# One layer of gated token mixers on eight cores: gates and the branch sum in the own banks' layout, the last output blocks with exchanged operands, sixteen raw slots

## The chip, the cores and the metric

The kernel runs on all 8 cores of one Trainium2 chip. The metric is the device time of the slowest core, in microseconds (us). PE is TensorE, DVE VectorE, ACT ScalarE, POOL GpSimd, SP SyncE, whose queue issues all DMAs.

## The reference

One decoder layer for 256 tokens of width 1024, in float32. Three token mixers run in parallel, and each is gated and projected:

```
proj = rms_norm(x) @ w_in            # q, k, v, gates and merge gates of all mixers
y_a = rms_norm(gla(q, k, v, decay)) * silu(gla_gate)
y_b = nsa(q, kv, sigmoid(nsa_g)) * silu(nsa_gate)
y_m = memory_attention(q, rms_norm(mem) @ w_mem_kv) * silu(mem_gate)
z = einsum('bscw,cwd->bscd', stack(y_a, y_b, y_m), w_branch)
out = x + sum(sigmoid(merge) * z, over the three) @ w_out
```

gla is linear attention with a decay per channel (4 heads), nsa is sparse attention (16 heads; compressed, selected and window keys), and memory attention reads 256 memory tokens (4 heads).

## The kernel before

Every core computes the output of its own 32 tokens (TO) and, of all 256 tokens, the keys and values that it needs. It therefore reads all weights: `STREAM` lists 148 pieces ("ticks") of mostly 512 KB, that is 128 partitions by 1024 floats, in the order in which SP issues them and PE consumes them. The pieces of one product are a job: mga, mgb, mgm (merge gates), gg, ng, mg (gates; gg and ng have 16 and 48 further columns), gqk, gv, nq, mq (queries, keys, values), kv0 to kv2 and mk0, mk1 (keys of all tokens), cmp0, cmp1 (compression), mv, za, zb, zm (the branches), out. `raw` holds 15 slots, each as wide as the widest piece; SP waits before piece n until piece n-15 has been used (`weights`, L514).

A job on the core's own tokens is an OWN job. Its tokens are the stationary operand (128x32), the weights move, and four products of 256 columns fill the four quadrants of partitions of one of two own banks (`own_part`, L702): token q*32+s on the partitions, 256 of the 1024 channels on the columns. `own_copy` (ACT, L1014) copies the bank to `stage`, and `fold` (PE, L727) turns it with two transposes into the other layout, channels on the partitions, in a ring of three banks. From there ACT makes the sigmoids (`gate_exp`), DVE the gates (`gate_out`), the branches (`gv_out`, `mv_out`, `yb_out`), the branch sum (`mix`: one product for za, a product and an addition for zm and zb) and the last addition of x (`final`, L1459). A job on all tokens is a WIDE job: ACT and DVE split each weight block in two parts (`hi` L1021, `lo` L1250), and PE makes three products of them (L653 to L655, L660 to L663).

The order on each engine is written out by hand in `ORDER`: `*n` stands for the next n pieces, the names are steps. In it SP's queue is

```
x.0 xo vectors *1 x.1 *3 rope *12 sums *1 mask *12 gla *18 mem *101
```

`gla` is nine small loads, `mem` the memory tokens (1 MB). `mem` waits for the last rope steps (`kv_rope`, `q_rope`, DVE L1217, L1219), since it overwrites their tables. A rope step in its turn waits for the finishing step two before it on POOL (`q_finish`, L1527), and `q_finish` for `q_rstd` on ACT. `decay` (PE, L774) makes the decay sums, `att` (L806) and `mixed` (L950) are products of attention, `cmp_fold` (L817) adds two halves of a compression job.

At the end come eight out pieces, own_copy, fold, `final`, and the store of 128 KB.

Of the kernel before, what the change touches and what calls it, by code (L numbers as in the profile page):

```python
# [76 lines left out]
def read_stream(text):  # L77

    pieces = []
    for job, count in (run.split("*") for run in text.split()):  # L80
# [7 lines left out]
PIECES = {j: JOB[j][4] for j in JOB}  # L88
FIRST = {j: TICKS.index((j, 0)) for j in JOB}
END = {j: TICKS.index((j, PIECES[j] - 1)) + 1 for j in JOB}  # L90

# [4 lines left out]
OWN = sorted((j for j in JOB if j[:2] not in ("kv", "mk")), key=lambda j: FIRST[j])  # L96
WIDE = sorted((j for j in JOB if j[:2] in ("kv", "mk") or j == "gqk"), key=lambda j: FIRST[j])
STAGED = [j for j in OWN if j != "nq"]

RAW_SLOTS, SPLIT_SLOTS, STAGES = 15, 3, 2  # L100
SPLIT = [(tick, d) for tick, (job, _) in enumerate(TICKS) if job in WIDE for d in range(JOB[job][3])]

# [3 lines left out]
        x.0 xo vectors *1 x.1 *3 rope *12 sums *1 mask *12 gla *18 mem *101  # L106
""",
    "pe": """
        xt_turn.2 xt_turn.1 xt_turn.3 *1 xt_turn.0 *10 vc_turn.1 *6 vc_turn.0 *1 fold.mga k_turn.0.1 *4 k_turn.0.0
        *5 fold.gg k_turn.1.0 alpha.0 *1 alpha.1 *1 k_turn.1.1 *8 decay.0 decay.1 decay.2 q_turn *1 k_turn.2.0 *1  # L110
        decay.3 k_turn.2.1 *1 s.0 s.1 *1 s.2 p_turn.0 *2 s.3 pv.0 p_turn.1 p_turn.2 *4 pv.1 *5 pv.2 fold.gqk *1
        p_turn.3 *2 cmp_fold.0 *2 own_att.0 kc *2 own_att.1 *2 cs att *5 mixed.a.1 *1 cmp_fold.1 *2 fold.ng cs_turn
        mixed.a.0 *1 vc *1 mt_turn.0 o_cmp *1 pv.3 mt_turn.1 *1 mt_turn.3 *3 mt_turn.2 *3 yb_turn *7 fold.mq *5
        fold.mgb *7 mk_sum ms *5 mp_turn mixed.m.0 *2 mixed.m.1 fold.gv *2 fold.mgm *6 fold.mg *7 fold.mv *10
        fold.za *9 fold.zb *1 fold.zm *8 fold.out
""",
    "act": """
        x_stat.0 x_stat.1 hi xt_hi.2 xt_hi.3 xt_hi.1 hi xt_hi.0 hi hi hi hi hi hi sincos kv_square.0.1
        kv_square.0.0 hi kv_rstd.0.0 hi hi vc_turned.1 own_copy.mga hi vc_turned.0 kv_rstd.0.1 hi lr_out hi
        gate_exp.mga hi hi kv_square.1.0 kv_square.1.1 own_copy.gg kv_rstd.1.0 hi gate_exp.gg k_turned.1.0  # L120
        kv_rstd.1.1 hi hi hi k_turned.1.1 hi hi q_square hi alpha_log.1 hi alpha_log.0 kv_square.2.0 kv_rstd.2.0
        kv_square.2.1 hi decay_exp.0 decay_exp.1 q_rstd k_turned.2.0 decay_exp.2 kv_rstd.2.1 q_turned decay_exp.3
        k_turned.2.1 s_exp.0 hi hi s_exp.1 hi own_copy.cmp0 s_exp.2 s_exp.3 hi mem_square.0 hi hi hi own_copy.gqk
        gq_out cmp_gelu.0 own_copy.cmp1 cs_exp gates_exp own_copy.ng mem_square.1 mem_rstd cmp_gelu.1 gate_exp.ng hi mt_hi.0
        mt_hi.3 own_copy.mgb own_copy.mq mt_hi.1 mt_hi.2 hi hi hi hi hi hi hi hi hi mk_square.0 hi hi
        hi hi hi own_copy.mgm gate_exp.mgb hi mk_square.1 mk_rstd ms_exp own_copy.gv own_copy.mg own_copy.mv
        gate_exp.mg own_copy.za gate_exp.mgm own_copy.zb own_copy.zm own_copy.out
# [9 lines left out]
        gate_out.mg mv_out mix.a mix.m mix.b final  # L137
""",
    "pool": """
        rope_tables kv_finish.0.1 kv_finish.0.0 cmp_blocks.0 kv_finish.1.0 kv_finish.1.1 q_finish kv_finish.2.0  # L140
        kv_finish.2.1 cmp_blocks.1 level_q level_k
""",
}
# [67 lines left out]
def layer(nc, io):  # L211
    ring_bank, ring_before = ring_plan()
    ctx = ExitStack()
    with ctx:
# [352 lines left out]
        def _(pe):  # L567
# [51 lines left out]
            def inputs_ready(job, s):  # L619
# [8 lines left out]
                if s:  # L628
                    return
# [1064 lines left out]
```

## Time and profile before

| what | value |
|---|---|
| median of the 2 runs | 281.02 us (280.68 to 281.36) |
| the profiled execution | 278.88 us |
| its span, slowest core (core 3) | 277.1 us |
| granted clock of TensorE, mean of core 3 | 0.893 |
| busy PE, DVE, ACT, POOL | 224.9, 86.7, 90.8, 34.8 us |
| bytes moved | 81.73 MB |

The span goes from the first to the last instruction; the execution's time has some 1.8 us around it. Busy time is the union of an engine's instructions. The clock is the share of 2.4 GHz that was granted; its two levels are 0.5 and 1.0. The DMA share is the mean busy share of the core's 16 DMA engines. All rows below are of core 3 if they don't say otherwise.

### The profile page before, as it was taken

To read this page: it belongs to the slowest core of one execution; us is meant where nothing else is said; L and a number is where in the kernel's file an instruction comes from. 1 tells how busy PE (TensorE), PEld (TensorE's weight loads), DVE (VectorE), ACT (ScalarE), POOL (GpSimd) and SP (SyncE) were. 2 spreads that over 40 slices of the span, in tenths; PEclk is the share of its full clock that TensorE was granted. 3 is DMA by queue.
4 is the path that set the end of the run, shared out by engine and by line. 5 is a ranking of instruction groups with operands and counts; after the bars stand their busy time and mean duration, and the time that the engine had idled before them with its cause. 6 is when DMAs were issued, how large, how long until landed. Compare 5 with 4: busy or idle time off the path is not lost.

```text
span 277.1 us, 4776 instructions; the slowest of 8 cores (272.1 to 277.1 us)
## 1 busy us (share of the span) xinstructions
PE 224.9 (81%) x1941; PEld 140.3 (51%) x1941; DVE 86.7 (31%) x177; ACT 90.8 (33%) x208; POOL 34.8 (13%) x51
## 2 busy tenths in 40 slices
PE   0179969887999999999999876989975984677763
PEld 0147737552576467786776534967853741111120
DVE  1363343165356125512431364543321101000020
ACT  2563544237257344500253245441422002200100
POOL 4000260474101480001200000000000000000000
PEclk9998999998699999999979979999997799555559
DMA  6999999999999799999999999999999999999981
GB/s 174 299 187 319 333 321 308 308 294 234 306 297 308 275 287 308 306 304 321 294 316 337 271 333 261 337 313 300 322 262 348 305 309 344 341 337 343 310 280 46
DMA packets 30488, 81.73 MB, mean 295 GB/s; under 512 B 4491, under 2 KB 9442, under 8 KB 30467
## 3 DMA queue, kind: packets, MB, share of 16 engines
q1 hardware_dynamic: 30467, 81.44, 94.2%
q8 instruction: 15, 0.25, 0.3%
q14 instruction: 6, 0.05, 0.1%
HBM read 81.29 MB, written 0.13 MB: 294 GB/s over the span
## 4 chain that ended last, share of the span: by engine, by line
PE 53%; DMA 25%; ACT 8%; DVE 6%; POOL 3%; issue 3%; SPq 1%; ACTq 0%; POOLq 0%; DVEq 0%
PE ps L702 11%; DMA raw<-in_w_branch 11%; DMA raw<-in_w_out 7%; PE ps L660 5%; DMA raw<-in_w_mem_kv 5%; PE ps L662 4%; PE ps L663 4%; PE ps L653 4%; PE ps L584 3%; PE ps L654 3%; PE ps L655 3%; PE ps L690 3%; DMA xtok<-in_x 3%; PE ps L950 2%; DVE wlo L1250 2%
## 5 line engine op out<-in xcount | busy, mean ns | idle before, releaser
L1250 DVE TENSOR_TENSOR wlo<-raw,whi 128x512 fp32r<-128x512 f32 x48 | 35.1, 741 | 41.3 <-ACT whi L1021 41.3
L702 PE MATMUL ps<-raw,xon 128*32 128x256 f32 x576 | 45.5, 418 | 2.4 <-ACT stage L980 2.4
L1021 ACT CAST whi<-raw 128x512 fp32r<-128x512 f32 x48 | 29.2, 619 | 48.2 <-PE ps L663 18.8
L660 PE MATMUL ps<-xth,whi 128*128 128x256 f32 x96 | 28.5, 297 | 3.1 <-issue 1.6
L662 PE MATMUL ps<-xtl,whi 128*128 128x256 f32 x96 | 27.1, 282 | 0.0
L663 PE MATMUL ps<-xth,wlo 128*128 128x256 f32 x96 | 27.1, 282 | 0.0
L653 PE MATMUL ps<-whi,xth 128*128 128x512 f32 x48 | 21.6, 449 | 5.8 <-DVE wlo L1250 3.5
L1014 ACT COPY stage<-ps 128x256 f32<-128x256 f32 x13 | 4.9, 375 | 61.9 <-PE ps L702 61.9
L702 PEld LDWEIGHTS ps<-raw,xon 128*32 128x32 f32 x576 | 15.9, 116 | 17.1 <-issue 8.9
L660 PEld LDWEIGHTS ps<-xth,whi 128*128 128x128 f32 x96 | 18.3, 190 | 8.7 <-issue 8.3
L654 PE MATMUL ps<-wlo,xth 128*128 128x512 f32 x48 | 20.0, 416 | 0.0
L655 PE MATMUL ps<-whi,xtl 128*128 128x512 f32 x48 | 19.9, 415 | 0.0
L662 PEld LDWEIGHTS ps<-xtl,whi 128*128 128x128 f32 x96 | 18.3, 191 | 0.0
L663 PEld LDWEIGHTS ps<-xth,wlo 128*128 128x128 f32 x96 | 18.3, 191 | 0.0
L653 PEld LDWEIGHTS ps<-whi,xth 128*128 128x128 f32 x48 | 9.9, 206 | 13.2 <-issue 5.5
L979 ACT ACT_TABLE_LOAD x6 | 7.7, 1283 | 14.4 <-PE ps L817 9.3
L1558 POOL TENSOR_TENSOR share_b<-share_c,vect 64x480 f32<-64x480 f32 x8 | 11.4, 1427 | 5.8 <-DVE share_c L1244 5.3
L702 PE MATMUL ps<-raw,branch_b 128*32 128x256 f32 x64 | 8.6, 633 | 4.2 <-DMA raw<-in_w_branch 4.1
L655 PEld LDWEIGHTS ps<-whi,xtl 128*128 128x128 f32 x48 | 9.8, 204 | 2.4
L654 PEld LDWEIGHTS ps<-wlo,xth 128*128 128x128 f32 x48 | 9.9, 206 | 1.7
L702 PE MATMUL ps<-raw,branch_m 128*32 128x256 f32 x64 | 8.6, 633 | 1.9 <-DMA raw<-in_w_branch 1.8
L1255 DVE SCALAR_TENSOR_TENSOR xtl<-ps,vect,xth 128x256 fp32r<-128x256 f32 x16 | 6.9, 478 | 9.1 <-ACT xth L980 9.1
(226 smaller groups left out, 301.1 us busy)
## 6 DMA issues: line engine op xcount, KB each, us to landing
raw<-in_w_in SPq DMA_DIRECT2D x76, 512.0 KB, 12.7
raw<-in_w_branch SPq DMA_DIRECT2D x24, 512.0 KB, 15.2
raw<-in_w_mem_kv SPq DMA_DIRECT2D x16, 512.0 KB, 14.8
raw<-in_w_in SPq DMA_DIRECT2D x8, 536.0 KB, 13.6
raw<-in_w_in SPq DMA_DIRECT2D x8, 520.0 KB, 13.3
raw<-in_w_out SPq DMA_DIRECT2D x8, 512.0 KB, 18.6
raw<-in_w_cmp_k SPq DMA_DIRECT2D x4, 512.0 KB, 13.4
raw<-in_w_cmp_v SPq DMA_DIRECT2D x4, 512.0 KB, 14.1
```

Of the source, the lines that this page charges most:

```text
L584: ins = pe.transpose(bank[0:m, n * k:(n + 1) * k], src, ident[0:k, 0:k])
L653: pe.matmul(o, xth[:, k, own], hi, start=start, stop=False)
L654: pe.matmul(o, xth[:, k, own], lo, start=False, stop=False)
L655: ins = pe.matmul(o, xtl[:, k, own], hi, start=False, stop=stop)
L660: pe.matmul(o, hi[:, c], xth[:, k, :], start=start and m % 2 == 0, stop=False, skip_group_check=True)
L662: pe.matmul(o, hi[:, c], xtl[:, k, :], start=False, stop=False, skip_group_check=True)
L663: ins = pe.matmul(o, lo[:, c], xth[:, k, :], start=False, stop=stop, skip_group_check=True)
L690: ins = pe.matmul(own_bank(job)[u * GN:(u + 1) * GN, 0:CHID], blocks[:, int(job[3]), k, :, :].rearrange("p g n -> p (g n)"), w[:, d, :], s ...
L702: ins = pe.matmul(o, own_x(job, k, q), cols, start=start, stop=stop, skip_group_check=True)
L1021: act.copy(hi_part(tick, d), unsplit(tick, d)).then_inc(hi_done.sem, 1)
L1250: tt(lo_part(tick, d), unsplit(tick, d), hi_part(tick, d).bitcast(F32), ALU.subtract).then_inc(lo_done.sem, 1)
L1558: tt(dst, src, pe_, ALU.add).then_inc(cmp_blocks_done.sem, 1)
```

## The change

Gates and branch sum stay in the own banks' layout. `gate_exp` reads the own bank instead of a folded one, `gate_out` multiplies in the own bank's layout, and the new step `gated` puts the gate on gv and mv before they are turned (for gv with the factor of its norm, from the new `gv_stat`). The ng gate is applied in `o_out`. `mix` sums the three branches in the own layout, and one `fold.z` turns the sum, which ACT copies out (`acc_out`). So the folds of mga, gg, ng, mgb, mgm, mg, za, zb and zm and their own copies are gone; the own bank of such a job is free for the job after next only when the gate, the gated value or the mix has been read.

The last two of the eight 128-row blocks of w_out come as four pieces ("end") of 256 KB, each of one block and half of the columns. The weights are now the stationary operand (128x128) and `acc` moves (32 columns), so the result has the layout of the output at once. Before them `out_fold` adds the turned sum of the first six blocks into the same two banks (the wide ones). `final` and the store are in two halves.

`raw` is one run of 16384 floats per partition in which the pieces are laid one behind the other; SP waits for the readers of what a piece overwrites. That makes 16 plain pieces, 15 where gg or ng pieces lie. The orders of the stream and of all engines are new.

```diff
+        "zm": ("w_branch", 0, D, 1, 8), "out": ("w_out", 0, D, 1, 6), "end": ("w_out", 0, NCOL, 1, 4)}
 STREAM = """
-    mga*2 kv0*2 gg*1 kv0*2 gg*1 mga*2 gg*1 mga*4 kv1*2 gg*5 kv1*2 nq*4 kv2*1 nq*1 kv2*1 nq*3 kv2*2 cmp0*4 gqk*4
-    cmp1*1 gqk*3 cmp1*1 gqk*1 ng*2 cmp1*1 ng*1 cmp1*1 ng*3 mq*1 ng*2 mq*5 mgb*2 mq*2 mgb*6 gv*3 mk0*1 mgm*1 mk0*2
-    gv*2 mk0*1 mgm*1 mk1*1 mgm*4 mk1*1 gv*1 mgm*2 mk1*2 gv*2 mg*7 mv*1 mg*1 mv*4 za*1 mv*1 za*1 mv*1 za*2 mv*1 za*4
-    zm*1 zb*2 zm*2 zb*1 zm*1 zb*3 zm*1 zb*1 zm*1 zb*1 zm*2 out*8
+    mga*3 kv0*2 mga*1 kv0*1 gg*1 mga*2 kv0*1 mga*1 gg*3 mga*1 kv1*1 gg*1 kv1*1 nq*1 gg*3 kv1*2 nq*4 kv2*1 nq*2
+    kv2*1 nq*1 cmp0*1 kv2*1 cmp0*1 kv2*1 cmp0*2 gqk*1 cmp1*3 gqk*5 cmp1*1 gqk*2 ng*8 mq*3 mgb*3 mq*1 mgb*1 mq*2
+    mgb*1 mq*1 mgb*2 mq*1 mgb*1 mgm*2 gv*1 mgm*2 mk0*2 mgm*1 mk0*2 mgm*1 gv*4 mgm*1 gv*1 mk1*1 mgm*1 mk1*3 gv*1
+    mg*2 gv*1 mg*4 za*1 mg*2 mv*7 za*2 mv*1 za*5 zm*4 zb*1 zm*1 zb*3 zm*1 zb*2 zm*1 zb*2 zm*1 out*6 end*4
-RAW_SLOTS, SPLIT_SLOTS, STAGES = 15, 3, 2
+RAW_FLOATS, SPLIT_SLOTS, STAGES = 16384, 3, 2
 "sp":
-        x.0 xo vectors *1 x.1 *3 rope *12 sums *1 mask *12 gla *18 mem *101
+        vectors xo x.0 *1 x.1 *5 rope *14 gla *5 mask *9 sums *14 mem *102
 "pe":
-        ... *5 mp_turn mixed.m.0 *2 mixed.m.1 fold.gv *2 fold.mgm *6 fold.mg *7 fold.mv *10
-        fold.za *9 fold.zb *1 fold.zm *8 fold.out
+        ... *3 mp_turn mixed.m.0 mixed.m.1 fold.gv *18 fold.mv *16 fold.z *6 fold.out *4
 "act":
-        kv_square.2.1 hi decay_exp.0 decay_exp.1 q_rstd k_turned.2.0 ...
-        ... own_copy.mgm gate_exp.mgb hi mk_square.1 mk_rstd ms_exp own_copy.gv own_copy.mg own_copy.mv
-        gate_exp.mg own_copy.za gate_exp.mgm own_copy.zb own_copy.zm own_copy.out
+        q_square hi q_rstd kv_square.2.1 kv_square.2.0 kv_rstd.2.0 decay_exp.0 hi ...
+        ... mk_square.1 mk_rstd ms_exp gv_stat gate_exp.mg acc_out own_copy.out
 "dve":
-        ... gv_out mixed_gain.m.1 mixed_gain.m.0 gate_out.mg mv_out mix.a mix.m mix.b final
+        ... gated.gv mixed_gain.m.1 mixed_gain.m.0 gv_out gate_out.mg gated.mv mix.a mv_out mix.b mix.m final.0 final.1
@@ def own_bank_free(job)
+                elif old in MERGES:
+                    pe.wait_ge(gate_read_done.sem, gate_read_done.of(old))
+                elif old in GATES:
+                    pe.wait_ge(gate_out_done.sem, gate_out_done.of(old))
+                elif old in ("gv", "mv"):
+                    pe.wait_ge(gated_done.sem, gated_done.of(old))
+                elif old[0] == "z":
+                    pe.wait_ge(mix_done.sem, mix_done.of(old[1]))
+            def end_part(tick):
+                pe.wait_ge(raw_sem(tick), raw_value(tick))
+                k, half = PIECES["out"] + TICKS[tick][1] // 2, TICKS[tick][1] % 2
+                for c in range(HB):
+                    ins = pe.matmul(out_half(half)[:, c, :], raw_piece(tick)[:, 0, c * P:(c + 1) * P], acc[:, k, :],
+                                    start=False, stop=(k == KB - 1), skip_group_check=True)
+                ins.then_inc(piece_done.sem, 1)
+            def out_fold():
+                wide_banks_free("out")
+                pe.wait_ge(own_copy_done.sem, own_copy_done.of("out"))
+                for half in range(2):
+                    columns = ident[:, half * 2 * TO:(half + 1) * 2 * TO].rearrange("p (q s) -> p q s", q=2)
+                    bank = out_half(half).rearrange("p (q i) s -> p i q s", i=2)
+                    for i in range(2):
+                        pe.matmul(bank[:, i], staged("out")[:, i * P:(i + 1) * P], columns, start=(i == 0), stop=False,
+                                  skip_group_check=True)
             def gate_exp(job):
-                act.wait_ge(fold_done.sem, fold_done.of(job))
...
+                act.wait_ge(*job_end(job))
+                dst = merge[job[2]][:, :] if job in MERGES else gate[GATE_OF[job[0]]]
+                f(dst, own_bank(job)[:, 0:QW], ACT.Exp, scale=-1.0).then_inc(gate_read_done.sem, 1)
+                act.wait_ge(gate_read_done.sem, gate_read_done.of(job))
                 sigmoid_of_exp(dst).then_inc(gate_exp_done.sem, 1)
             def mix(c):
-                dve.wait_ge(fold_done.sem, fold_done.of(f"z{c}"))
+                dve.wait_ge(*job_end(f"z{c}"))
...
+                settled(tt(merge[c][:, :], src, merge[c][:, :], ALU.mult))
                 dve.wait_ge(mix_done.sem, mix_done.of(c) - 1)
+                tt(mtmp[:, :], mtmp[:, :], merge[c][:, :], ALU.add).then_inc(mix_done.sem, 1)
+            def final(half):
+                dve.wait_ge(piece_done.sem, piece_done.of(NTICK - 2 + half))
+                own = slice(HB * half, HB * half + HB)
+                tt(result[:, own, :], out_half(half), xot[:, own, :], ALU.add).then_inc(final_done.sem, 1)
```

## Rows read from the trace of the kernel before

**Rows 1.** The page's slices of the span, DMA line, and its line of bytes.

```profile
DMA  6999999999999799999999999999999999999981
...
HBM read 81.29 MB, written 0.13 MB: 294 GB/s over the span
```

**Rows 2.** Spans and clocks of the slowest and the fastest core.

```profile
core 3: 277.1 us, clock 0.893
...
core 7: 272.1 us, clock 0.901
```

**Rows 3.** Windows: length, PE, PEld, DVE, ACT, POOL busy (instructions), clock, DMA share, GB/s.

```profile
60.00:70.00 10.00, 8.28 (x50) 3.49 (x48) 5.35 (x13) 5.50 (x16) 5.96 (x7) 0.88 0.92 243
...
90.00:100.00 10.00, 9.36 (x55) 5.32 (x54) 1.01 (x4) 3.52 (x10) 6.28 (x7) 1.00 0.85 298
...
110.00:150.00 40.00, 39.71 (x469) 29.05 (x467) 11.99 (x23) 10.75 (x27) 3.08 (x2) 0.96 0.98 310
230.00:260.00 30.00, 20.56 (x160) 4.23 (x156) 1.28 (x3) 3.45 (x9) 0.00 (x0) 0.58 1.00 337
```

**Rows 4.** Waits of SyncE: us in total, times, longest.

```profile
SPq L514 <- PE ps L702: 93.5, 64, 6.5
```

**Rows 5.** DMA issues of the page: count, KB each, median us to landing.

```profile
raw<-in_w_in SPq DMA_DIRECT2D x76, 512.0 KB, 12.7
```

**Rows 6.** Timeline of SyncE: start, us, engine, line, operation.

```profile
47.67 4.59 SPq L541 DMA_DIRECT2D w<-in_w_cmp_k  x2
...
61.16 4.48 SPq L514 DMA_DIRECT2D raw<-in_w_in  x7
...
81.08 2.08 SPq L514 DMA_DIRECT2D raw<-in_w_in  x2
94.00 0.38 SPq L556 DMA_DIRECT2D share_m<-in_mem  x1
```

**Rows 7.** A window of 2 us, columns as in rows 3.

```profile
94.00:96.00 2.00, 2.00 (x18) 0.97 (x14) 0.00 (x0) 0.75 (x3) 1.34 (x2) 1.00 0.31 100
```

**Rows 8.** The chain of waits around the last kv2 piece: start, us, what.

```profile
86.38 1.01 PE ps L690 x8
87.39 0.95 PE ps L774 x2
...
89.11 0.95 PE ps L774 x2
```

**Rows 9.** Timeline around the last rope step, POOL and DVE.

```profile
92.08 1.04 POOL L1527 TENSOR_TENSOR share_k<-rope_a,rsq 128x512 f32<-128x512 f32 x1 [7.97 <-ACT rsq L980]
...
93.16 0.42 DVE L1217 TENSOR_TENSOR rope_a<-ps,share_m 128x256 f32<-128x256 f32 x1 [2.96 <-POOL share_k L1527]
```

**Rows 10.** Timeline of the tail; out of the last column: idle before, and its releaser.

```profile
270.43 0.64 PE L702 MATMUL ps<-raw,acc 128*32 128x256 f32 x8 [0.64 <-DMA raw<-in_w_out]
...
272.92 0.64 PE L702 MATMUL ps<-raw,acc 128*32 128x256 f32 x8 [0.60 <-DMA raw<-in_w_out]
...
273.62 0.37 ACT L1014 COPY stage<-ps 128x256 f32<-128x256 f32 x1 [11.13 <-PE ps L702]
...
274.05 0.44 PE L727 MATMUL ps<-ident,stage 128*128 128x128 f32 x2 [0.49 <-ACT stage L1014]
274.52 0.42 DVE L1459 TENSOR_TENSOR result<-ps,xot 128x256 f32<-128x256 f32 x1 [9.35 <-PE ps L727]
```

**Rows 11.** Windows of the tail, columns as in rows 3.

```profile
266.00:268.00 2.00, 2.00 (x24) 1.09 (x20) 0.00 (x0) 0.00 (x0) 0.00 (x0) 0.50 0.89 279
...
270.00:272.00 2.00, 0.96 (x16) 0.32 (x16) 0.00 (x0) 0.00 (x0) 0.00 (x0) 1.00 0.24 98
```

**Rows 12.** The chain of waits: products of cmp_fold, att and mixed.m.0.

```profile
133.03 0.59 PE ps L817 x4
...
139.97 0.89 PE ps L806 x8
...
213.29 3.78 PE ps L950 x16
```

More of the change, by code:

```diff
@@ L95 @@
 GATE_OF = {"g": "a", "n": "b", "m": "m"}
[L96 removed]
+OWN = sorted((j for j in JOB if j[:2] not in ("kv", "mk") and j != "end"), key=lambda j: FIRST[j])
 WIDE = sorted((j for j in JOB if j[:2] in ("kv", "mk") or j == "gqk"), key=lambda j: FIRST[j])
[L98 to L101 removed]
+STAGED = [j for j in OWN if j in ("gqk", "cmp0", "cmp1", "mq", "out")]
@@ new lines, with jobs_of, place_pieces @@
+RAW_FLOATS, SPLIT_SLOTS, STAGES = 16384, 3, 2
+def jobs_of(tick, kind):
+    return [job for job in JOBS_OF[TICKS[tick][0]] if job in kind]
+def place_pieces():
+    places, readers, waited = [], [], {"own": -1, "wide": -1}
+    at = 0
+    for tick, (load, _) in enumerate(TICKS):
+        size = LOAD[load][2] * LOAD[load][3]
+        at = 0 if at + size > RAW_FLOATS else at
+        mine = []
+        for name, kind in (("own", OWN + ["end"]), ("wide", WIDE)):
+            over = [n for n, (first, end) in enumerate(places) if first < at + size and at < end and jobs_of(n, kind)]
+            if over and over[-1] > waited[name]:
+                waited[name] = over[-1]
+                mine.append((name, over[-1]))
+        places.append((at, at + size))
+        readers.append((mine, waited["own"]))
+        at += size
+    return [first for first, _ in places], [r for r, _ in readers], max(n - w for n, (_, w) in enumerate(readers))
@@ L111 @@
[L111 to L114, printed above, removed]
-        fold.za *9 fold.zb *1 fold.zm *8 fold.out
+        *2 xt_turn.3 xt_turn.2 xt_turn.1 xt_turn.0 *13 vc_turn.1 vc_turn.0 *4 k_turn.0.1 *2 k_turn.0.0 *8
@@ new lines @@
+        k_turn.1.0 alpha.0 alpha.1 *4 k_turn.1.1 *5 decay.0 *1 decay.1 decay.2 *1 k_turn.2.0 q_turn decay.3
+        k_turn.2.1 *1 s.0 *1 s.1 *2 p_turn.0 *1 s.3 p_turn.1 *1 s.2 *4 pv.0 *3 p_turn.2 *1 cmp_fold.0 *1 fold.gqk
+        *1 pv.1 *3 p_turn.3 pv.2 *1 kc own_att.0 *2 own_att.1 cs cmp_fold.1 *2 att *3 pv.3 *1 mixed.a.1 *1
+        mixed.a.0 vc *1 cs_turn *2 o_cmp mt_turn.0 *3 mt_turn.3 *2 mt_turn.2 mt_turn.1 *4 yb_turn *17 fold.mq *1
+        mk_sum *4 ms *3 mp_turn mixed.m.0 mixed.m.1 fold.gv *18 fold.mv *16 fold.z *6 fold.out *4
@@ L340, in signal @@
         def signal(engine, step, per=1):
-            return Signal(sem(f"{step}_done"), keys_of(engine, step), per)
+            return Signal(sem(f"{step}_done"), [k for k in keys_of(engine, step) if (step, k) != ("fold", ("out",))], per)
         def once(name, keys=((),)):
             return Signal(sem(f"{name}_done"), list(keys))
-        piece_done = Signal(sem("piece_done"), [(n,) for n in range(NTICK) if TICKS[n][0] in OWN])
+        piece_done = Signal(sem("piece_done"), [(n,) for n in range(NTICK) if jobs_of(n, OWN + ["end"])])
         wide_done = Signal(sem("wide_done"), SPLIT)
```

308 lines of the change are left out of this document (163 added, 145 removed).

## The prediction

> **What bounds the kernel now.** I read the page's row of DMA shares first, then the cores, then the windows, SyncE's waits and the tail. The share of the 16 DMA engines is 0.9 or more in all but four of the 40 slices, and 81.3 MB come from HBM [rows 1]. All cores read the same weights; the slowest takes 277.1 us, the fastest 272.1 us [rows 2]. In 110:150 the queue is 0.98 busy at 310 GB/s, and in 230:260, where PE is busy for only 20.6 of 30 us, 1.00 at 337 GB/s [rows 3]. So the stream of 148 weight pieces sets the time, and neither PE, ScalarE nor VectorE does. SyncE does wait 93.5 us for PE to free slots [rows 4], but a piece lands 12.7 us (median) after its issue [rows 5] and moves in about 1.7 us (524 kB at 310 GB/s): six to eight are in flight while SyncE waits, and the engines don't run dry. What is left to win lies where they do.
>
> There are three such places. (a) The small loads of the step gla hold SyncE from 47.67 to 61.16 us [rows 6]; no weight piece is issued, and 60:70 has share 0.92 and 243 GB/s [rows 3]. (b) The memory load waits in SyncE's queue for the last rope step and goes at 94.00, with the two pieces from 81.08 on as the last before it [rows 6]; 94:96 is 0.31 busy [rows 7], 90:100 0.85 [rows 3], 1.5 us lost. (c) The tail: the last piece releases PE at 272.92, and copy, turn, addition and store carry the span to 277.1, 4.2 us [rows 10]. The engines end unevenly: the share is 0.89 in 266:268 and 0.24 in 270:272 [rows 11], so the last landing is that of the engine furthest behind.
>
> **The change, part by part.** The sum is made against the profiled execution, 278.88 us (span 277.1), and scaled to the median of the two runs shown, 281.02.
>
> *Gates and branch sum in the own banks.* Net of the branch sum's own copy and turn, eight copies of ScalarE (0.37 us each, as the last one) and eight turns of PE (0.44 us at full clock) go [rows 10]: some 3 us of either engine, under a full DMA queue all along. I count 0; bounds 0 and -0.5, if PE frees slots earlier in the middle. What is added are waits. A bank is now held until the gate is done: the first mv piece follows the last mg piece directly and shares its bank, so PE stands through three ScalarE operations and one multiplication of about 0.42 us each (the size of the final addition, rows 10), 1.7 to 2 us; the first za piece waits for fold and gv_out, 1 us more. Behind them are queued only weight pieces, for which SyncE waits. Cover: six pieces or so in flight, 10 us. Without that cover they would cost 3 us. After the last branch piece the chain to the first output piece gets shorter by a copy, a turn and an addition, but PE then waits for the output pieces anyway: 0.
>
> *The new order of the stream.* Bytes are equal. The gla step moves from behind 29 pieces to behind 20; it keeps SyncE as long, and the queue in front of it is as full: 0, bounds +0.5 and -0.8 (all of the lost share of 60:70). The memory load goes behind 48 pieces, not 47, and the rope step that it waits for comes earlier. Before, PE is done with the last kv2 piece at 86.38; rope starts only at 93.16, since it waits for GpSimd's q_finish (92.08), and that for q_rstd, which stands behind two decay exponentials on ScalarE [rows 8, 9]. Now q_rstd stands ahead of them. The new chain: 86.38, plus two cmp0 pieces that PE now takes first (2 x 1.01), less two folds (2 x 0.44), gives 87.5; one decay step, 1.72 (87.39 to 89.11); its exponential and one split, three operations between 0.42 us (rows 10) and 1.04 us (the GpSimd row), I take 2.0 together; rope 1.2: 92.4 instead of 94.0 [rows 8 to 10]. With one more piece issued before and 1.6 us less to wait, about four pieces are in flight instead of two. That closes most of the 1.5 us: I take -1.2, bounds 0 and -1.5; if the chain comes 2 us later than reckoned, it closes nothing.
>
> *Sixteen slots.* 65,536 bytes a partition hold 16 plain pieces, 15 where the wider gg and ng pieces lie. One piece more in flight is worth little if the engines are busy: 110:150 stands at 0.98, so at most 0.8 us; I take -0.3, bounds 0 and -0.8 [rows 3].
>
> *The start.* vectors and x_own go ahead of x.0, whose issue comes some 0.9 us later, and with it the chain to the first turned piece; the rope loads go behind two more pieces. The share of the first slice is 0.6 and then 0.9 [rows 1]. Small transfers in front leave engines idle for part of that time: +0.4, bounds 0 and +0.9.
>
> *The tail.* Output pieces land 1.25 us apart (270.43 and, two pieces later, 272.92). Before, from the last release: 0.64 + 0.37 + 0.44 + 0.42 us and the gaps, end of the addition at 274.94 [rows 10]. Now out.5, the sixth piece, starts at 270.43 and is done at 271.07; copy 0.5 with gaps: 271.6; out_fold, four products with 64 columns, 0.59 [rows 12] and some 0.15 of drain: 272.3. Each end half is four products with 128x128 weights and 32 moving columns; the nearest rows are those of att, eight in 0.89, thus 0.45 a half. The first three are done at 273.65, the last at 274.2 with its drain; the addition on half the columns, 0.3: 274.6. So -0.35, and the smaller store gives another 0.1: -0.45. It was PE waiting for DMA; it is now PE that is late by 1.3 us. The price turns on TensorE's clock: mixed.m.0, with 128x128 weights, took 3.78 us for 16 at the half clock (0.236 each), against 0.147 each for cmp_fold [rows 12]. At half clock the sixteen products of the halves are 3.8 us, out.5 1.1 and the fold 1.25: end of the addition 277.4, +2.5.
>
> Here a page speaks against the change. The 512 KB pieces land 1.25 us apart, while each took more than 12 us from issue, so their latencies overlap, and four halves of 256 KB need not cost more than two pieces. The Trainium skill, DMA: Bandwidth & Descriptors, section on the anatomy of one DMA, fits about 2.0 us plus the bytes at 436 GB/s for each transfer (measured on another issuing path); if nothing overlapped, two transfers more would add 4 us. By that rule the tail would be longer; the spacing speaks against it.
>
> Sum: -1.2 - 0.3 + 0.4 - 0.45 = -1.55. Profiled 277.3; times 281.02/278.88: **279.5 us**, 0.5% faster.
>
> **Rivals.** (1) *The bandwidth is shared and the gaps are already used.* The idle time of one core is bandwidth for another; the cores fall idle at the same place, so only part of it is refilled. For it: the rate rises when a core's queue is full and PE quiet (337), and sinks elsewhere at equal share (310) [rows 3]. Then the mem gap gives nothing: +0.4 - 0.45, 281.0 us. The Trainium skill, HBM Reference, section Specifications, says that the two cores of a domain share its bandwidth, some 358 GB/s each; 337 lies just below it, and by that rule this rival would hold in full. (2) *Slower: the tail at half clock.* Place: the six output pieces and the four halves; price +2.5 - 1.1 = +1.4, 282.4 us. It decides if TensorE isn't granted 2.4 GHz by about 269 us. Before, the clock was at the half level in 266:268 and full in 270:272 [rows 11], after PE had worked four output pieces without a pause; now the output starts 1 us earlier, on fewer landed pieces, with a gap sooner. (3) *Both gaps close.* 2.2 us of bytes at (a) (67 GB/s missing for 10 us, at 310), 1.5 at (b), 0.8 from the slots, 0.45 at the tail: -4.9, 276.1 us. Against it: gla is as long as before. (4) *The cores' spread closes too*: the slowest comes as the fastest, 5.0 us lower [rows 2]: 274.5 us. (5) *A new wait drains the queue*: the mg to mv wait and the wait of mgm's bank for a copy that stands behind a split of a piece still to land; more than 10 us of standing PE before it costs anything, then one for one, 287 us or more.
>
> **From these the numbers.** Forecast 0.40, (1) 0.20, (2) 0.17, (3) 0.13, (4) 0.05, (5) 0.05. The range takes in (1) to (3) and the spread of each term: 274.8 to 283.6 us; the forecast's own is 278 to 281. Two per cent, about what can be told from no change, is 5.6 us: faster than 275.4 are (4) and part of (3), 0.12; slower than 286.6 only (5) and what I don't see, 0.06; within 0.82.
>
> **What would show it.** The mem issue at 92 to 93 us and the window after it above 0.6 busy; gla still some 13 us long; PE standing about 2 us at the first mv piece with the DMA share unchanged; the last landing within 2 us of 271.5; after it 1.3 us of halves on PE at full clock, 3 us or more at half. I am wrong if the last landing moves by more than 3 us, or if the span between it and the end grows beyond 4.5 us.

## The result, and the profile after

The kernel with the change takes 282.89 us (median of 27 runs, 279.76 to 292.45), the kernel before 280.66 beside it (26 runs); the ratio is 1.0054, 95% interval 1.0031 to 1.0077. It is slower by half a per cent, 1.5 us. Forecast was 0.5% faster; the time lies within the range given, but the sign is wrong, and a step of the sum is to blame. Ratios, their intervals and the 1.5 us, here and below, are of executions in which no die of the chip ran longer at a lower clock than the other, while medians and ranges take in all; the profiles of the first old end and of one block exchanged fell in a disturbed execution, and no number is taken from those two.

The cores first; core 3 is the slowest again, as in [rows 2].

```profile
core 3: 281.5 us, clock 0.877
...
core 6: 270.0 us, clock 0.906
```

The page's slices and bytes answer to [rows 1]. The bytes are equal and the rate is lower over a longer span: the two slices that were 8 and 1 at the end are now 2 and 0. The stream stops earlier, and the span goes on without it.

```profile
DMA  6967999999999779999999999899999999999920
...
HBM read 81.29 MB, written 0.13 MB: 289 GB/s over the span
```

The windows of core 3 (columns as in rows 3) answer to [rows 3, 11].

```profile
60.00:70.00 10.00, 8.70 (x62) 5.31 (x58) 5.92 (x8) 4.68 (x13) 5.70 (x4) 1.00 1.00 315
90.00:100.00 10.00, 10.00 (x51) 6.24 (x52) 4.11 (x13) 3.72 (x11) 4.57 (x5) 1.00 0.65 244
110.00:150.00 40.00, 39.84 (x465) 29.80 (x459) 14.10 (x27) 16.42 (x38) 3.08 (x2) 1.00 0.98 321
230.00:260.00 30.00, 19.63 (x162) 4.22 (x154) 0.85 (x2) 0.00 (x0) 0.00 (x0) 0.61 1.00 336
266.00:268.00 2.00, 1.53 (x16) 0.20 (x8) 0.00 (x0) 0.00 (x0) 0.00 (x0) 0.73 0.75 299
270.00:272.00 2.00, 1.49 (x7) 1.52 (x8) 0.00 (x0) 0.36 (x1) 0.00 (x0) 0.62 0.15 57
```

By core 3 alone the gap at the memory load has grown, 0.65 against 0.85. One core misleads here, and it misled the prediction too. These are the same ten microseconds in the trace of the kernel before, of cores 0, 2, 3 and 6 in this order (length, PE busy, clock, DMA share, GB/s):

```profile
90.00:100.00 10.00, 9.36 (x50) 1.00 0.63 209
...
90.00:100.00 10.00, 9.36 (x54) 1.00 0.54 154
...
90.00:100.00 10.00, 9.36 (x55) 1.00 0.85 298
...
90.00:100.00 10.00, 9.36 (x54) 1.00 0.52 172
```

and of the kernel after, cores 2, 3, 6 and 7:

```profile
90.00:100.00 10.00, 9.19 (x55) 1.00 0.71 251
...
90.00:100.00 10.00, 10.00 (x51) 1.00 0.65 244
...
90.00:100.00 10.00, 9.19 (x60) 1.00 0.99 326
...
90.00:100.00 10.00, 9.19 (x55) 1.00 0.98 332
```

The mean of all eight is 0.70 (234 GB/s) before and 0.82 (287) after. Core 3 had one of the two smallest gaps of the eight before.

For the rest I took two numbers from each core's trace, the landing of the last piece and the end of the last addition, and their means over eight cores. The last landing moved from 270.9 to 267.9 us: **the stream gained 3.0 us**. From the last landing to the end of the addition it was 2.3 us (2.1 to 2.8) and is 7.0 (5.1 to 8.2): **the end lost 4.7 us**. The mean span went from 275.3 to 276.9, the 1.6 us that the times show.

The end of core 3 in its timeline, to lay beside [rows 10]:

```profile
268.02 0.64 PE L756 MATMUL ps<-raw,acc 128*32 128x256 f32 x8 [0.49 <-DMA raw<-in_w_out]
...
269.28 0.64 PE L756 MATMUL ps<-raw,acc 128*32 128x256 f32 x8 [0.62 <-DMA raw<-in_w_out]
...
269.99 0.37 ACT L1086 COPY stage<-ps 128x256 f32<-128x256 f32 x1 [6.11 <-PE ps L756]
...
270.51 1.94 PE L781 MATMUL ps<-ident,stage 128*128 128x64 f32 x8 [0.58 <-ACT stage L1086]
272.14 6.95 PEld L727 LDWEIGHTS ps<-acc,raw 128*128 128x128 f32 x32
272.24 6.98 PE L727 MATMUL ps<-acc,raw 128*128 128x32 f32 x32
...
277.55 0.29 DVE L1549 TENSOR_TENSOR result<-ps,xot 128x128 f32<-128x128 f32 x1 [14.82 <-PE ps L727]
...
279.26 0.29 DVE L1549 TENSOR_TENSOR result<-ps,xot 128x128 f32<-128x128 f32 x1 [1.42 <-PE ps L727]
```

The last piece has landed at 271.8, while PE still works at the fold. The sixteen products of the four halves then stand as one block of 6.98 us with no wait in it, and the weight loads (PEld) fill the same 6.95. Count the instructions: sixteen products in the code, 32 in the trace. An f32 product is two instructions here; a turn is one, as the two turns of a fold are x2 in [rows 10].

Three windows of the same core show the clock, before, between and in the halves:

```profile
264.00:267.00 3.00, 3.00 (x28) 1.21 (x32) 0.00 (x0) 0.00 (x0) 0.00 (x0) 0.50 0.90 358
267.00:270.50 3.50, 1.81 (x24) 0.34 (x17) 0.00 (x0) 0.37 (x1) 0.00 (x0) 0.99 0.56 220
270.50:279.30 8.80, 8.71 (x40) 8.59 (x40) 0.33 (x2) 0.00 (x0) 0.00 (x0) 0.50 0.04 14
```

The clock was 2.4 GHz for the 3.5 us in which PE waited for pieces, and 1.2 GHz for all of the fold and the halves. Over the eight cores the halves took 5.17 to 6.98 us.

### The profile page after: what moved, and what is told of

The parts are those of the page before. It is cut to its first block, busy times and chain, and to the rows that moved or that the text cites. A ratio compares the mean times of both kernels' runs of the same rounds, so it can differ in the third digit from the quotient of the medians.

```text
span 281.5 us, 4772 instructions; the slowest of 8 cores (270.0 to 281.5 us)
## 1 busy us (share of the span) xinstructions
PE 228.7 (81%) x1947; PEld 148.8 (53%) x1947; DVE 90.7 (32%) x180; ACT 87.5 (31%) x198; POOL 36.3 (13%) x51
## 4 chain that ended last, share of the span: by engine, by line
PE 53%; DMA 29%; SPq 9%; DVE 4%; ACT 3%; issue 2%; POOL 0%; POOLq 0%; ACTq 0%; DVEq 0%
DMA raw<-in_w_branch 13%; PE ps L756 11%; DMA raw<-in_w_out 7%; SPq L546 6%; DMA raw<-in_w_in 6%; PE ps L699 5%; DMA raw<-in_w_mem_kv 4%; PE ps L701 4%; PE ps L702 4%; PE ps L692 3%; PE ps L619 3%; PE ps L741 3%; PE ps L693 3%; PE ps L694 3%; PE ps L727 2%
## 5 line engine op out<-in xcount | busy, mean ns | idle before, releaser
L1327 DVE TENSOR_TENSOR wlo<-raw,whi 128x512 fp32r<-128x512 f32 x48 | 38.4, 814 | 44.9 <-ACT whi L1103 44.7
L692 PE MATMUL ps<-whi,xth 128*128 128x512 f32 x48 | 22.6, 472 | 9.4 <-DVE rope_b L1296 4.8
L693 PE MATMUL ps<-wlo,xth 128*128 128x512 f32 x48 | 21.0, 437 | 0.0
L694 PE MATMUL ps<-whi,xtl 128*128 128x512 f32 x48 | 20.8, 432 | 0.0
L1648 POOL TENSOR_TENSOR share_b<-share_c,vect 64x480 f32<-64x480 f32 x8 | 12.1, 1511 | 9.0 <-DVE share_c L1321 8.5
L756 PE MATMUL ps<-raw,branch_b 128*32 128x256 f32 x64 | 8.0, 587 | 4.9 <-DMA raw<-in_w_branch 4.9
L694 PEld LDWEIGHTS ps<-whi,xtl 128*128 128x128 f32 x48 | 10.4, 216 | 2.6
L693 PEld LDWEIGHTS ps<-wlo,xth 128*128 128x128 f32 x48 | 10.5, 219 | 2.0
L756 PE MATMUL ps<-raw,branch_a 128*32 128x256 f32 x64 | 6.2, 475 | 5.5 <-DMA raw<-in_w_branch 4.0
L756 PE MATMUL ps<-raw,branch_m 128*32 128x256 f32 x64 | 7.8, 604 | 2.8 <-DMA raw<-in_w_branch 2.3
```

The costliest lines, as they stand in the source:

```text
L692: pe.matmul(o, xth[:, k, own], hi, start=start, stop=False)
L693: pe.matmul(o, xth[:, k, own], lo, start=False, stop=False)
L694: ins = pe.matmul(o, xtl[:, k, own], hi, start=False, stop=stop)
L756: ins = pe.matmul(o, own_x(job, k, q), cols, start=start, stop=stop, skip_group_check=True)
L1327: tt(lo_part(tick, d), unsplit(tick, d), hi_part(tick, d).bitcast(F32), ALU.subtract).then_inc(lo_done.sem, 1)
L1648: tt(dst, src, pe_, ALU.add).then_inc(cmp_blocks_done.sem, 1)
```

## The experiments

Fourteen runs were made, of twelve kernels (two ran twice), in four groups; those of a group ran on one chip, each compared with the kernel before on that chip. The theory on record was that the end's price is at fault and the body (all of the change but its end) gains; the main rival, that the body is slower and the end is only where it shows.

**The old end alone restored.** out in eight pieces again, copied, turned, added and stored at once:

```diff
-        ... "out": ("w_out", 0, D, 1, 6), "end": ("w_out", 0, NCOL, 1, 4)}
+        ... "out": ("w_out", 0, D, 1, 8)}
...
-            def final(half):
...
-                tt(result[:, own, :], out_half(half), xot[:, own, :], ALU.add).then_inc(final_done.sem, 1)
+            def final():
+                dve.wait_ge(fold_done.sem, fold_done.of("out"))
+                tt(result[:, :, :], folded("out"), xot[:, :, :], ALU.add).then_inc(final_done.sem, 1)
```

> The changed kernel with the end of the kernel before: eight output pieces of 512 KB in the own orientation, one copy, one fold, one addition, one store; all else as changed. Theory A, the exchanged operands cost the tail and the rest gains: the mean over the cores of the time from the last landing to the end of the last addition was 2.3 us before and 7.0 us after, and the last landing came 3.0 us earlier, so this kernel keeps the second and gives back the first: 3 us faster than before, ratio 0.989, tail 2.3 us. Theory B, the earlier landing of one profiled execution is chance or belongs to the halves, and the new waits for the own banks cost what is missing: ratio 0.998 or more.

The medians are 281.46 us against 283.26, the ratio 0.9891, interval 0.9829 to 0.9953. The same kernel ran again in the third group:

> The same kernel as the one with the old end alone restored, run again so that the next three have it beside them on one chip. Theory: what the change does ahead of its end is a gain of 2.5 to 3 us that its end hides, so about 0.990 of the kernel before. Rival: the first run flattered it, and the value is 0.995 to 1.000.

0.9898, interval 0.985 to 0.9945; mean last landing 266.9, from there to the end of the addition 2.56 us. The two runs agree to 0.1%. With their mean, 0.9895, the body is a gain of 1.05%, 2.9 us, and the end costs 1.6% (1.0054/0.9895). The theory stands.

**The new end alone, in the kernel before.** The same edit the other way round.

> The kernel before with only the new end: six output pieces, the four exchanged halves, the turned sum added into the wide banks, halves of addition and store; order, slots and gates as before. Theory A: the tail alone costs 7.0 less 2.3 us, 4.7 us, ratio 1.017. Theory B: the tail by itself costs 1 us or less, ratio 1.004 or less.

1.0118, interval 1.006 to 1.0175. Theory B's 1.004 lies outside the interval, theory A's 1.017 just inside. From the last landing to the end of the addition it took 4.94 us on average, 2.6 more than in the kernel before and not 4.7: on four of the eight cores the clock was full in the halves (0.99 to 1.00), and there it took 3.62 to 3.65 us, 1.3 more. (The last landing, 271.8 on average, can't be laid beside the 270.9 of the kernel before, as the kernel before takes 2.6 us more on this chip.) On core 1, where the clock was full, the timeline reads:

```profile
271.79 1.07 PE L748 MATMUL ps<-ident,stage 128*128 128x64 f32 x8 [0.58 <-ACT stage L1049]
272.65 3.65 PEld L697 LDWEIGHTS ps<-acc,raw 128*128 128x128 f32 x32
272.70 3.71 PE L697 MATMUL ps<-acc,raw 128*128 128x32 f32 x32
...
276.45 0.29 DVE L1495 TENSOR_TENSOR result<-ps,xot 128x128 f32<-128x128 f32 x1 [0.60 <-PE ps L697]
```

So the halves are 3.71 us at 2.4 GHz, 0.23 us a product, and 6.98 at 1.2 GHz. The pieces that they replace cost PE 0.64 us a block at the full clock [rows 10] and 1.08 at the half (264.89 on core 1 of the changed kernel); exchanged, a block is 1.86 and 3.49. That is the core of it: with the weights' piece as the stationary operand each product loads 128 columns to multiply 32. The load sets the pace, not the moving columns: out_fold, with the same 128 columns to load and 64 moving ones instead of 32, took 0.27 us a product (1.07 for four), only 0.04 more. The Trainium skill, TensorE: Matmul & The Clock Gate, section on LDWEIGHTS, puts the load at the number of columns over 1.2 in nanoseconds, whatever the rows. By that an estimate for 128 columns is 107 ns, near the 116 ns that each of the 32 instructions took at the full clock; at the half clock the trace has 218 ns, twice the rule, and the measurement decides. Two blocks land in some 2.5 us (the release times above and [rows 10] are 1.25 us apart), so that their 3.71 us of work can't be hidden behind their own landing at either clock.

**Idle products to lift the clock.** After each piece from the 129th on, two products of 128 columns that nobody reads, four after the last whole output piece:

```diff
+                    if tick >= 128:
+                        idle_products(4 if tick == 145 else 2)
```

> The changed kernel, with two further products of 128 columns on TensorE after each piece from the 129th on and four after the last output piece; they go to a bank that nobody reads any more, so that the engine is busier. Theory A1, half of the tail's price is the clock at its half level (the 32 instructions of the halves took 6.98 us at the half level, 3.71 us at the full one): with the clock full in the tail it is 3.3 us shorter and the ratio to before 0.995. Rival A2, the price lies in the order (copy, turned sum, then halves) and TensorE stays at the half level or the added products delay it: ratio 1.005 or more.

0.9985, interval 0.9953 to 1.0018: level with the kernel before, 0.7% below the changed one by the two ratios, which is less than theory A1 wanted (0.995) and more than rival A2 allowed (1.005). From the last landing to the addition's end it took 4.49 us on average; the halves took 3.71 to 3.78 us on four cores and 4.09 to 4.80 on the others, whose clock was at the half level for part of them. Core 4, with the clock at 1.00 in 266:270 and 0.98 in 270:275:

```profile
268.89 1.00 PE L787 MATMUL ps<-ident,stage 128*128 128x64 f32 x8
269.73 3.71 PE L733 MATMUL ps<-acc,raw 128*128 128x32 f32 x32
```

Of the 4.7 us of the end, at least 2.5 are thus the clock (7.0 to 4.5), and at most 2.2 are there at full clock too; the four cores above have 1.3. Added to the body's -2.9, 2.2 gives -0.7 us, 0.9975; measured, 0.9985.

**One block exchanged instead of two.**

```diff
-        ... "out": ("w_out", 0, D, 1, 6), "end": ("w_out", 0, NCOL, 1, 4)}
+        ... "out": ("w_out", 0, D, 1, 7), "end": ("w_out", 0, NCOL, 1, 2)}
```

> The changed kernel with one block of the output exchanged (two halves) instead of two blocks (four halves). Theory A: PE starts the turned sum one piece later (1.25 us) and does two halves less (1.74 us each at the half clock), so the tail is 2 us shorter, 5 us, and the ratio to before 0.998. Theory B: the tail doesn't set the end and the ratio stays at 1.005.

0.9948, interval 0.9904 to 0.9993: between the whole exchange (1.0054) and none (0.9895), as a price that goes by the block makes it. Theory A's 0.998 lies in the interval, B's 1.005 outside.

**The memory load alone, in the kernel before.** The reciprocal of q ahead of the decay exponentials, the load behind one more piece:

```diff
-... sums *1 mask *12 gla *18 mem *101
+... sums *1 mask *12 gla *19 mem *100
-... alpha_log.0 kv_square.2.0 ... decay_exp.0 decay_exp.1 q_rstd k_turned.2.0
+... alpha_log.0 q_rstd kv_square.2.0 ... decay_exp.0 decay_exp.1 k_turned.2.0
```

> The kernel before with one part of the new order alone: the query's norm factor ahead of the decay exponentials on ScalarE, and the memory load one weight piece later in SyncE's queue. If the gap at the memory load is what the new order gains (in 90 to 100 us the share rose from 0.70 to 0.83, the mean of the cores, and the landings went from 0.6 us later before it to 3.2 us earlier after it): 2 to 3 us faster than before, ratio 0.991. If the gain comes from elsewhere: ratio 0.998 or more.

0.9975, interval 0.9946 to 1.0004: not the 0.991 of a gain that is all in the gap, and close to the 0.998 of one that comes from elsewhere. The gap did close, 0.96 of the transfers' time on average in 90:100 against 0.70, and piece 53 landed 3.0 us earlier. By the end 0.9 us of that was left; the interval of the ratio just takes in no gain at all. Its windows of core 5 show where it went:

```profile
90.00:100.00 10.00, 10.00 (x56) 5.48 (x55) 0.86 (x4) 3.04 (x8) 4.87 (x6) 1.00 0.93 317
110.00:120.00 10.00, 10.00 (x88) 7.42 (x88) 3.54 (x6) 4.33 (x10) 0.00 (x0) 1.00 0.78 265
120.00:130.00 10.00, 10.00 (x111) 7.25 (x110) 2.51 (x3) 0.65 (x2) 0.67 (x1) 1.00 0.72 233
```

TensorE is busy 10.00 of 10 us and the transfers fall to 0.78 and 0.72: the pieces wait for TensorE to free their slots (SyncE's waits in 105:130 on core 0 are all for PE, 22.2 us). On average over the cores 120:130 is 0.82 in this kernel, 0.95 in the one before, 0.96 in the changed one. The gap had been hiding a second bound behind it.

**The memory load three pieces earlier, with the old end.** The contrary edit, in the kernel with the old end and with the copy of mq first (further below):

```diff
-... mask *9 sums *14 mem *100
+... mask *9 sums *11 mem *103
```

> The same with 16 slots, and the mem load three pieces earlier in the queue, so that the queue stands at it longer: its issue stays near 94 us, as it waits for the last reader of the memory that it overwrites, with three pieces fewer in flight. Theory: a gap of some 3 to 4 us in 90 to 100 us that this kernel, whose TensorE has fewer instructions from 90 to 130 us than the one before (x313 against x324), can't give back: 0.9 to 1.3% above the one with mem at its place. Rival: TensorE, busy 10.00 of 10 us from 100 to 130 us, is the bound of this stretch, so that a gap ahead of it is hidden: within 0.3% of the one with mem at its place. The run of the kernel before with mem one piece later and the reciprocal earlier (0.9975, with 0.96 of the transfers' time in 90 to 100 us against 0.70, then 0.89 and 0.82 in 110 to 130 us against 0.98 and 0.95) speaks for the rival.

1.0102, interval 1.0036 to 1.0168, against 0.9906 in the same group with the load at its place: 2.0% slower, more than the 0.9 to 1.3% expected. Core 1, its load's issue and the two windows around it:

```profile
97.18 0.37 SPq L588 DMA_DIRECT2D share_m<-in_mem  x1
```

```profile
90.00:100.00 10.00, 9.95 (x53) 6.10 (x51) 3.38 (x10) 3.64 (x11) 4.57 (x5) 1.00 0.27 97
100.00:110.00 10.00, 5.92 (x34) 3.65 (x34) 0.00 (x0) 3.99 (x10) 0.61 (x1) 0.96 0.99 280
```

The share is 0.27 there and 0.53 on average (0.91 with the load at its place), and TensorE then starves, 5.92 of 10 us. On average 0.25 pieces were in flight at the load's issue, against 3.6. The mean last landing came 2.6 us later, 0.9%; in the profiled execution the slowest core lost more, as the cores fell apart (spans 265.9 to 280.9 us, against 267.5 to 274.3). So the place of this one load in the queue, at nearly the same time of issue (94.3 on average, 93.5 with the load at its place), is worth 1 to 2% by itself.

**Work added to TensorE behind the gap.** It was meant to put the removed turns back. With the old end, one idle product behind each of 12 pieces from the 47th, then three:

```diff
+                    if 46 <= tick < 58:
+                        idle_products(1)      # in the second kernel 3
```

> The kernel with the old end alone, with one idle f32 product of 128 columns behind each of the 12 weight pieces from the 47th on (90 to 120 us), as much as TensorE's turns that the change took out: 12 times 0.36 us, 4.3 us. It computes the same; the products go into a bank that nobody reads then. Theory: from 100 to 130 us, TensorE at 10.00 of 10 us, the stream runs at TensorE's pace, and the turns taken out let the gain of the filled gap through: put back, the mean landing of the 66th piece moves from 131.6 by 2 us or more, and the time by 0.4 to 0.9% (0.994 to 0.999 of the kernel before). Rival: the pieces in flight cover it, the landing moves by less than 0.7 us, and the ratio stays at 0.990.

> The same with three idle products behind each of the 12 pieces, 13 us. Theory: no cover is left, the landing of the 66th piece moves by 8 us or more, and the time by 2.5% or more. Rival: the order of the pieces gives TensorE enough slack afterwards, and less than a third of the 13 us is left at the end, under 1.5%.

The bank was in use after all: the idle products overwrite part of the attention's sum, so these two don't compute the same; the other work and its order stay.

Two things in the expectations don't hold in the traces. First, the sizes. On core 3 the next product starts 0.31 us after a piece's last one without idle products, 0.55 us after it with one and 1.00 with three; all 12 together are some 3.4 and 8.8 us, not 4.3 and 13, and they ran at 114 to 148 us over the cores. Secondly, these are not turns put back. The trace of the kernel before has no fold at all in 70:128 (core 3, the instructions of fold's line L727 alone: length, PE, PEld, clock, DMA share, GB/s):

```profile
60.00:70.00 10.00, 0.44 (x2) 0.20 (x2) 0.88 0.92 243
70.00:128.00 58.00, 0.00 (x0) 0.00 (x0) 0.96 0.95 299
128.00:150.00 22.00, 0.39 (x2) 0.26 (x2) 0.92 1.00 314
```

The fold at 129.4 is that of gqk, which the change keeps. So the two kernels show what added work costs in this stretch, and not what the change took out of it.

Measured: 1.001 (0.9977 to 1.0042), and for three idle products 288.58 us against 284.56, 1.4% by the medians (1.6% as the ratios are taken, without an interval from four executions). Against the 0.9898 of the old end alone, on another chip, 3.4 us of idle products cost 1.1%, 3 us, and 5.4 us more another 1.1 to 1.5%, 3 to 4 us. Both expectations of the time are met or passed (2.5% or more for the three). The landing of the 66th piece can't be read across chips, since this chip was 2 us behind at the 29th piece, before anything differed; between the two kernels, on one chip, it moved by 1.0 us, that of the 86th by 4.2, the last by 3.3. The expectation of 8 us at the 66th was wrong, cover lasts longer than that. Where it ended, core 7 of the second shows (windows, as in rows 3), to lay beside core 5 of the memory load alone:

```profile
120.00:130.00 10.00, 10.00 (x89) 7.54 (x87) 2.75 (x5) 4.12 (x12) 0.00 (x0) 1.00 1.01 319
130.00:140.00 10.00, 10.00 (x108) 8.14 (x107) 1.29 (x2) 0.37 (x1) 0.00 (x0) 1.00 0.77 241
```

TensorE is full and the transfers are at 0.77: in this stretch work added to TensorE costs roughly 0.6 to 0.9 us for each us of it.

**The 16th slot.** Room for 15 pieces, in the body with the old end, and again with the mq order below:

```diff
-RAW_FLOATS, SPLIT_SLOTS, STAGES = 16384, 3, 2
+RAW_FLOATS, SPLIT_SLOTS, STAGES = 16080, 3, 2
```

> The changed kernel with the end of the kernel before and room for fifteen pieces (16080 floats a partition) instead of sixteen. If the new order of the queues brings the earlier landing, it is within 0.4 us of the one with sixteen; if the sixteenth slot brings it, it is 2 to 3 us slower than that, ratio near 1.00.

> The same with room for 15 pieces instead of 16. Theory, from the prediction's term: the 16th slot is worth 0.3 us, so within 0.1 to 0.3% of the one with 16. Rival: with TensorE at 10.00 of 10 us in each ten from 80 to 130 us the slot is what lets the stream run on while TensorE is late, and it is worth 1 to 1.5 us, 0.4 to 0.5%.

0.9945 (0.9903 to 0.9988) against 0.9891 with 16 in the first group, 0.9874 (0.9823 to 0.9926) against 0.9906 in the third. The signs differ, and the mean of the two differences is 0.1%: no worth of the slot shows, though with these intervals anything up to about 1 us stays open.

**The copy of mq ahead of the split of mem_kv.** In the changed kernel ScalarE stands 13 us on the first piece of mem_kv, and the copy of mq is queued behind it; PE loses 5 us there. Both rows are of core 3, timeline:

```profile
163.26 0.62 ACT L1103 CAST whi<-raw 128x512 fp32r<-128x512 f32 x1 [13.41 <-DMA raw<-in_w_mem_kv]
169.90 0.39 ACT L1056 ACTIVATE share_v<-ps 128x256 f32<-128x256 f32 x1 [6.02 <-PE ps L756]
```

```profile
164.85 1.22 PE L941 MATMUL ps<-vbd,cpt 64*128 64x256 f32 x2 [5.00 <-DVE cpt L1414]
```

ScalarE's order (VectorE's is changed to fit):

```diff
-... cs_exp hi own_copy.mq hi mt_hi.0 mt_hi.3 mt_hi.2 ...
+... cs_exp mt_hi.0 own_copy.mq mt_hi.3 hi hi mt_hi.2 ...
```

> The changed kernel with the old tail, and the copy of mq and two of the turned memory blocks ahead of the first splits of mk0 on ScalarE, o_out ahead of them on VectorE. In the changed kernel ScalarE waited 13.4 us for the landing of the first mk0 piece, TensorE stood 5.0 and 2.5 us behind it, and the DMA share was 0.95, 0.93 and 0.98 from 160 to 190 us. If that waiting costs the stream: 1 us faster than the one with the old tail alone, ratio to before 0.985. If the pieces in flight cover it: the same ratio as that, 0.989.

> The same kernel as the one with the old end and the copy of mq and two of its rounded parts ahead of the casts of mem_kv. Theory: in the changed kernel ScalarE stood 13.41 us on the first piece of mem_kv with the turn of mq queued behind it, and the transfers' share fell to 0.95 and 0.93 in 160 to 180 us; taken away it is worth 1 to 2 us, so 0.983 to 0.987 of the kernel before, and 0.4 to 0.7% below the old end alone in this call. Rival: the transfers make it up later, within 0.1% of the old end alone.

0.987 (0.9814 to 0.9926) and 0.9906 (0.9872 to 0.9941); beside the second, in the same group, the old end alone has 0.9898. The wait for that landing is gone in the trace, this is core 4:

```profile
160.31 0.39 ACT L1050 ACTIVATE share_v<-ps 128x256 f32<-128x256 f32 x1 [0.62 <-PE ps L753]
```

TensorE was busy for 18.0 of 20 us in 160:180 on average, against 15.3 with the old end alone, and the transfers stood at 1.01 against 0.97, but no gain shows: 13 us of standing ScalarE and 5 of TensorE under a full queue cost less than these runs can tell, as the prediction says of its waits. With intervals of 0.3 to 0.6% either way, up to about 1 us stays open.

**The same, with the load three pieces later.**

```diff
-... mask *9 sums *14 mem *100
+... mask *9 sums *17 mem *97
```

> As the one with mq first, and the memory load three weight pieces later in SyncE's queue, so that SyncE doesn't stand in front of it. If the gap at the memory load is still worth something (share 0.83 in 90 to 100 us, 1.7 us lost): 1 to 2 us faster than with mq first alone, ratio to before 0.980. If the memory tokens then come late for their norm and the work behind it: no gain.

0.9873, interval 0.9822 to 0.9923, as without (0.987): 90:100 is full (0.98 against 0.95), and 120:130 falls from 0.98 to 0.86. The same exchange as with the memory load alone: once the gap is shut, TensorE in 100 to 130 us is next. This kernel and its three neighbours (mq first twice, and with 15 slots), at 0.987 to 0.991 of the kernel before, beat both kernels shown.

## Why the prediction was wrong

**The step that failed is the tail's price**, in the words "the nearest rows are those of att, eight in 0.89, thus 0.45 a half". The eight of that row are four products, not eight, for the trace shows two instructions for each f32 product; a half, with four products, is thus 0.89 and not 0.45, and measured 0.93. The same slip is in the fold, 0.59 for what took 1.08 us (the x4 of [rows 12] are two products), and in the half-clock case, 3.8 for what took 6.98. With the right counts the prediction's own sum has PE late by some 3.6 us and not 1.3, and its tail term at full clock is +1.8 and not -0.45. The term measured +4.7, and +1.3 to +2.2 where the clock is full. The count could have been made from the profile before: eight instructions stand in [rows 10] for each output piece, for which the code issues four products.

**The clock.** The second rival named the place (fold and halves at 1.2 GHz), and on core 3 it came so, with 7.7 us from the last landing to the end where there were 2.1: +5.6 (+4.7 on average over the cores), where it had +2.5. Its 282.4 us lies near what was measured, and that is luck: its end was too cheap by some 2 us, and its body, at -1.1, gained too little by as much. I gave it 0.17 because the clock was full in 270:272 before [rows 11]; it was full after the change too, until 270.5, and was gone for the halves. Cores 2 and 4 stood at the half level from 245 us on. What decided it stays open: with the new end in the kernel before, four of eight cores kept it throughout.

**The memory load.** Right in kind, wrong in its size and its mechanism. The issue came at 97.9 us on core 3, on average over the cores at 93.8 (94.1 before), not at 92.4: it waits for the last rope step of k, and no longer for q. A row of VectorE's timeline, and one of SyncE's waits:

```profile
97.41 0.48 DVE L1296 TENSOR_TENSOR rope_b<-ps,share_m 128x128 f32<-128x128 f32 x2
```

```profile
SPq L588 <- DVE rope_b L1296: 7.2, 1, 7.2
```

What helped is the other half of that step, more pieces ahead of it: on average 2.6 in flight at the issue instead of 1.1. Its place alone, with nearly the same time of issue, moved the last landing by 2.6 us in the experiment above. And I priced the gap from core 3 alone, 0.85, thus 1.5 us to be had; the eight cores' mean, 0.70, is 3 us.

**Gates and turns, "I count 0".** No run refutes this term, and none shows it. After the gap TensorE sets the pace from 100 us on, and work added there costs roughly 0.6 to 0.9 of its own length; but of the removed turns none lay there, as the windows above show. What was wrong is "neither PE, ScalarE nor VectorE does": it came from a share of 0.98 in 110:150, which was a mean over 40 us, and from a kernel in which the gap ahead gave TensorE time to catch up.

**What stays open.** The memory load alone is worth 0.7 us of the body's 2.9, the slot and the order around mq nothing that shows. The other 2 us or so come from the rest of the change, its new order of pieces and steps above all. In that order three of the four cmp1 pieces, which take PE longer than an own piece (1.08 us at 129.73 on core 3 against 0.64 in [rows 10]), are among the first 44, where before they were the 45th, 49th, 53rd and 55th; that this is what keeps the transfers going behind the gap is an argument, and no run separates it.

**What held.** The sign that was named for being wrong came in: more than 4.5 us between the last landing and the end, 7.0. The waits added came much as forecast, 1.85 us at the first mv piece (1.7 to 2 forecast) and 1.54 at the first za piece (1 forecast), with the share at 1.00 in 220:230.

```profile
221.30 0.64 PE L756 MATMUL ps<-raw,branch_a 128*32 128x256 f32 x8 [1.54 <-issue]
224.65 3.23 PE L756 MATMUL ps<-raw,share_k 128*32 128x256 f32 x56 [1.85 <-DVE branch_m L1469]
```

The start: +0.3 us at the 15th piece, +0.4 at the 29th, where +0.4 was said. The step gla holds SyncE from 33.22 to 44.85 instead of 47.67 to 61.16 [rows 6], the gap left 60:70 (0.92 to 1.00 on core 3) and went to 40:50, and by the 47th piece nothing had been won (+0.6). The slot can't be told from nothing. Rival (1), that shared bandwidth eats the gap, doesn't fit: with equal bytes the last landing came 3 us earlier. On core 3 the four halves had landed by 271.8, 2.5 us after the last whole piece at 269.3, as the last two whole pieces had before. The fixed part of some 2 us for each transfer, which the Trainium skill gives in DMA: Bandwidth & Descriptors, section on the anatomy of one DMA (for another issuing path), thus overlaps here, as the prediction took it.

Put together: the body measured -3.0 for a forecast of -1.1, the end +4.7 for -0.45; in all +1.7 for -1.55 (+1.6 in the spans). The two errors have opposite signs, and that the time still lies within the range is owed to this.

## What to carry to other kernels

Before a row is used as a price, count its instructions against the loop that issues them; here each f32 product stands twice. The halves, forecast at 1.8 us, took twice that at one clock and four times at the other. Exchanging operands to save a turn puts the wide side on the weight load, and at the end of a kernel it can pay only if PE's work on the last pieces is shorter than their landing; here it was 1.86 us a block against 1.25. When a gap in the stream is priced, take all cores, and ask which engine had been catching up in it; the gap's worth is what that engine then allows: closing it gave 0.25% in the kernel before, and widening it cost 1 to 2% in the changed one.

## What the runs showed of the hardware

An f32 product with 128 x 128 weights and 32 moving columns takes 0.23 us at 2.4 GHz and 0.44 at 1.2 GHz, in two load-and-multiply pairs, and the loads fill its time (3.65 of 3.71 us for sixteen). An f32 turn is one instruction. Idle products behind each of the last pieces raised the granted clock's mean over the kernel from 0.88 to 0.91 (changed kernel, by core) to 0.92 to 0.95; four of the eight cores then ran the halves in 3.71 to 3.78 us and the others in 4.09 to 4.80, where the changed kernel has 5.17 to 6.98. SyncE at a load that waits blocks every piece behind it: three pieces' difference in its place changed the time by 2%, while 13 us of standing ScalarE changed nothing that these runs can tell. Behind the gap, from 100 to 140 us, with TensorE busy 10.00 of 10 us, work added to it cost roughly 0.6 to 0.9 of its length, and the DMA share fell to 0.77.
